# Forgetting attention: chunks of the maxima in front of pairs of weighings

### What does this kernel compute?

```
fq, fk, fv = heads(fq, 8), heads(fk, 8), heads(fv, 8)
log_f = log_sigmoid(f_logit + b_f);  logcum = cumsum(log_f)
# forgetting attention, per block of 128 queries
logits = einsum('bhqd,bhkd->bhqk', qi, k) / sqrt(64)
bias   = where(kpos <= qpos, logcum[q] - logcum[k], -inf)
probs  = softmax(logits + bias);  out = einsum('bhqk,bhkd->bhqd', probs, v)
# latent attention: the same sweep, 8 heads of 96, a mask by chunks of 64, scale 1 / sqrt(96)
```

### Which lines change?

The loop over the weighings of a unit takes them two at a time. Ahead of each two stands the share of the list that stood ahead of either of them. For a list of three, "weigh, C, weigh, C, weigh, C, weigh" becomes "C, weigh, weigh, C, C, weigh, weigh"; a list of four becomes two and two, one of five two and three, one of six three and three. The order within the list, and everything on the other engines, stays.

```
             extra = beside[divmod(i, UNITS)]
-            for b in range(UNIT):
-                for x in extra[len(extra) * b // UNIT:len(extra) * (b + 1) // UNIT]:
+            for b in range(0, UNIT, 2):
+                for x in extra[len(extra) * b // UNIT:len(extra) * (b + 2) // UNIT]:
                     score_chunk(x)
-                weigh(i, b)
+                for k in range(2):
+                    weigh(i, b + k)
```

### What does the profiler show before the change?

One profiled execution on the slowest core, in us unless ns is written; L12 is line 12 of the kernel. 1 busy time (PEld: TensorE's weight loads), 2 busy tenths in 40 slices (PEclk: granted clock), 3 DMA queues, 4 the chain that ended last, 5 costly groups with the idle time before them and its releaser, 6 DMA issues.

```text
span 665.7 us, 10608 instructions; the slowest of 8 cores (661.7 to 665.7 us)
## 1 busy us (share of the span) xinstructions
PE 642.2 (96%) x4022; PEld 559.0 (84%) x4022; DVE 488.8 (73%) x892; ACT 320.2 (48%) x525; POOL 113.6 (17%) x89
## 2 busy tenths in 40 slices
PE   4989999999999999999999999999999999999995
PEld 4879998989989897788888867678899999999994
DVE  5699988889777895788888687668666555555554
ACT  5565355555444663554434334333465444444443
POOL 1236414524434115710000011000000000000000
PEclk9999999999999999899999999999999999999998
DMA  7883523534523229444552132204557655555521
GB/s 187 239 233 118 152 75 89 144 89 96 135 92 117 81 65 220 106 112 105 119 128 65 45 115 64 64 1 114 171 189 235 191 186 187 188 189 188 191 95 63
DMA packets 71219, 87.22 MB, mean 131 GB/s; under 512 B 37368, under 2 KB 55736, under 8 KB 70520
## 3 DMA queue, kind: packets, MB, share of 16 engines
q1 hardware_dynamic: 70881, 86.03, 45.8%
q10 hardware_dynamic: 288, 0.52, 0.2%
HBM read 72.77 MB, written 13.80 MB: 130 GB/s over the span
## 4 chain that ended last, share of the span: by engine, by line
PE 87%; DVE 6%; DMA 4%; ACT 2%; issue 1%; SPq 0%; DVEq 0%; ACTq 0%
PE psum L2063 30%; PE psum L249 28%; PE psum L1705 5%; PE psum L1719 5%; PE psum L1430 4%; PE psum L1359 2%; DMA k_work_raw<-x_own_t 2%; PE psum L1403 2%; PE psum L1405 2%; PE psum L1351 2%; PE psum L1360 2%; PE psum L783 1%; PE psum L778 1%; PE psum L776 1%; DMA k_latt<-w_kv 1%; DVE f_part_max L1280 1%
## 5 line engine op out<-in xcount | busy, mean ns | idle before, releaser
L249 PE MATMUL psum<-k_work_hi,p_wk_hi 128*128 128x256 f32 x320 | 90.4, 282 | 3.3 <-DVE p_wk_lo L551 3.3
L249 PE MATMUL psum<-k_work_lo,p_wk_hi 128*128 128x256 f32 x320 | 89.8, 281 | 0.0
L249 PE MATMUL psum<-k_work_hi,p_wk_lo 128*128 128x256 f32 x320 | 89.7, 280 | 0.0
L1936 DVE TENSOR_TENSOR c_w_lo<-k_w_raw,c_w_hi 128x1024 fp32r<-128x1024 f32 x48 | 58.5, 1222 | 31.3 <-ACT c_w_hi L1844 31.2
L249 PEld LDWEIGHTS psum<-k_work_hi,p_wk_hi 128*128 128x128 f32 x320 | 60.4, 189 | 5.6 <-DVE p_wk_lo L551 5.3
L249 PEld LDWEIGHTS psum<-k_work_lo,p_wk_hi 128*128 128x128 f32 x320 | 60.1, 188 | 0.2
L249 PEld LDWEIGHTS psum<-k_work_hi,p_wk_lo 128*128 128x128 f32 x320 | 60.2, 188 | 0.0
L249 PE MATMUL psum<-k_value_hi,k_work_lo 128*128 128x512 f32 x128 | 50.9, 398 | 0.0
L249 PE MATMUL psum<-k_value_hi,k_work_hi 128*128 128x512 f32 x128 | 50.7, 396 | 0.0
L1844 ACT ACTIVATE c_w_hi<-k_w_raw 128x1024 fp32r<-128x1024 f32 x48 | 49.0, 1046 | 1.8 <-DVE k_work_raw L1638 1.1
L2063 PE MATMUL psum<-k_work_hi,c_w_hi 128*128 128x256 f32 x176 | 49.5, 281 | 0.2 <-DVE k_work_lo L1941 0.2
(11 more groups left out here) (286 smaller groups left out, 1883.1 us busy)
## 6 DMA issues: line engine op xcount, KB each, us to landing
k_w_raw<-w_ff SPq DMA_DIRECT2D x64, 512.0 KB, 4.5
k_work_raw<-x_t SPq DMA_DIRECT2D x32, 256.0 KB, 4.0
feat<-k_latt SPq DMA_DIRECT2D x32, 256.0 KB, 2.8
v_dram<-p_raw_rest SPq DMA_DIRECT2D x16, 256.0 KB, 2.7
k_w_raw<-w_o SPq DMA_DIRECT2D x8, 512.0 KB, 5.5
p_raw_rest<-w_kv SPq DMA_DIRECT2D x5, 596.0 KB, 6.7
p_wk_hi<-feat SPq DMA_DIRECT2D x4, 512.0 KB
p_wk_lo<-feat SPq DMA_DIRECT2D x4, 512.0 KB, 6.9
```

The costliest lines, as they stand in the source:

```text
L249: op = nc.tensor.matmul(out, w[i], a[j], start=start and k == 0, stop=stop and k == 2, skip_group_check=shared)
L1936: nc.vector.tensor_tensor(w_lo[i % RING], raw[:, i % RAW, :], w_hi[i % RING].bitcast(F32), ALU.subtract).then_inc(w_ready, 1)
```

### How long did it take before?

| what | value |
|---|---|
| time, median of 3 runs | 668.78 us |
| profiled execution | 667.52 us, span 665.7 us |
| TensorE, whole span | 642.2 us, 96% |
| VectorE, whole span | 488.8 us, 73% |
| TensorE in 268 to 378 us | 107.10 of 110.00 us, granted clock 0.98 |
| VectorE in 268 to 378 us | 88.11 of 110.00 us |
| ScalarE in 268 to 378 us | 48.39 of 110.00 us |

### Did it help?

New time over old: 1.009, so slower.

| what | before | after |
|---|---|---|
| ratio of times, 95% interval | 1 | 1.009 (1.0061 to 1.0119) |
| profiled execution | 667.52 us | 672.38 us |
| span of the slowest core | 665.7 us | 670.5 us |
| spans of the eight cores | 661.7 to 665.7 us | 664.7 to 670.5 us |

The kernel became slower by 0.9%, about 6 us: 668.56 us (median of five) times 1.009 is 674.6 us. The ratio leaves out executions in which a whole die ran at a lower clock; with them the five executions of after had a median of 690.76 us.

A forecast was written before the change was run, and what follows sets the result against it. TensorE (97% busy) and VectorE (80%) were taken as close to full from about 270 to 378 us; 1 to 3 us lost and 0 to 3 us saved summed to plus 1 us, giving 669.5 us, range 664.5 to 674.5.

The forecast's parts named there:

- one more weighing stands behind the waiting chunk: In about 25 units with chunks, two weighings follow the third chunk, not one: 0.05 to 0.1 us each, 1 to 3 us.
- joined weighings give 0 to 3 us back: At about 35 joins, fewer changes between chunks and weighings save under 0.1 us each, 0 to 3 us in all.
- the sum: Whole kernel: the cost of later unit ends and the saving from joins together give plus 1 us, within what runs differ by.
- The strongest way to slower: In some 28 units each pair's second chunk waits a whole 0.69 us reduction: about 19 us, 688 us; over 2% slower 0.03.

### Why was the prediction wrong?

**The time.** Forecast: 669.5 us, no difference that counts, at most 674.5. Measured: slower by 0.9%, about 674.6 us. That the time would stay within 2% held; that it would not move did not.

**The main cause.** A chunk (one or two matmuls whose result VectorE reduces to maxima) may start only when the chunk two before it has been reduced; a weighing (two matmuls on the values) need not wait for that. The loss has two parts of about equal size, and both come from where the chunks stand relative to VectorE's reductions. (1) In each unit the last chunk cannot start before an earlier one is reduced, and with the change more weighings stand behind it; the first unit, with six chunks, waits longer as well. The loop of forgetting attention takes 112.0 us in place of 109.2 on every core whose clock is whole, 2.8 us or 0.4%. (2) The longer waits in the first unit let TensorE's clock fall to its lower level at the start of the loop: on three cores of eight, for 3.4 to 10.2 us, where before it was one core for 3.4 us. Those cores' loops took 113.6 to 116.0 us, and the slowest core sets the time. With the new order in the first unit alone the kernel took 1.0053 times the time of before, although a core with a whole clock lost only 0.6 us (0.1%); with the old order in the first unit alone and the new one everywhere else it took 1.0038 times, with a loop of 111.3 us.

**That one more weighing stands behind the waiting chunk: right.** The prediction said that the third chunk stays where VectorE lets it start, that two weighings stand behind it in place of one, and that this costs 0.05 to 0.1 us a unit and 1 to 3 us in all. Measured: 2.1 us for all units but the first, with that one left in its old order. The size by unit was uneven: 0.04 us where three chunks stand beside wide weighings (208 to 256 columns), 0.13 beside narrow ones (64 columns) in even heads and 0.07 in odd ones, 0.28 in the three units with two transposed rows of maxima and three chunks of latent attention, and one kind of unit even 0.05 shorter. The mechanism shows in the units with two rows: there the last chunk starts 4.0 us into the unit in every order, and the next scores follow 0.72 us later with one weighing behind it, 0.99 with two, and 0.57 with none. With the last chunk of each unit but the first moved behind all weighings, the weighings still joined two by two, the loop took 108.8 us, less than before the change. And with the reductions cut to a quarter of their columns, the units in which no chunk waited any more took the same time in both orders within 0.03 us.

**That joined weighings give 0 to 3 us back: wrong, and this step pulled the sum down to plus 1.** The prediction set a whole alternation of a latent chunk and a weighing (0.68 us) beside four weighings in a row (0.81 us) and put the saving at under 0.1 us for each two set side by side. Neither shows one. Of the 0.68 us the weighing takes 0.13, from its start to the chunk's; the four in a row take 0.62 to the start of the next scores, 0.16 each:

```profile
364.50 0.36 PE L1430 MATMUL psum<-p_sums_home,p_wk_hi 128*96 128x112 f32 x2
364.63 0.48 PE L1359 MATMUL psum<-k_lat_hi,k_value_hi 128*128 128x512 f32 x1
...
367.10 0.81 PE L1430 MATMUL psum<-p_sums_home,p_wk_hi 128*96 128x64 f32 x8
367.72 0.34 PE L1403 MATMUL psum<-p_wk_hi,k_work_hi 67*128 67x192 f32 x1
```

Measured over whole units in which no chunk waits (with the reductions cut to a quarter of their columns), the new order is between 0.03 us shorter and 0.02 longer. With the term at zero the sum would have been plus 1 to 3 us.

**The first unit: left out.** It was counted like the others, at 0.05 to 0.1 us. It holds six chunks, now three and three, so that in each three the last one waits for the first one's reduction (TensorE idle for 0.70 and 0.57 us, 0.27 at most before): 8.42 us in place of 7.61, 0.8 us alone.

**The clock: not in the sum at all, and the largest term that failed.** The prediction had no term for a falling clock; it cost about 3 of the 6 us. The trace of before had the sign of it: the granted clock was 0.80 in 268 to 276 us on the slowest core, core 7, and 1.00 there on the seven others. It was the one stretch of the loop in which any core's clock fell, and the change put more idle time into just that stretch. That part (2) comes from the first unit is shown by the two runs that gave the new order to the first unit alone and to all others alone: four cores of eight with half clock, and one. Over all seven profiled kernels it is 10 cores of 24 with the new order in the first unit and 2 of 32 with the old one. Which of the first unit's waits does it, and why on some cores only, stays open. The Trainium skill, in "TensorE: Matmul & The Clock Gate", section "A second HAM failure mode: psum-queue depth-cycling", tells of a bf16 kernel that cycles through PSUM banks, whose short idle times between groups of matmuls come often enough that the clock goes back and forth between its two levels. The traces here agree that short idle times are enough, since none of TensorE's from the start of the loop to the fall was longer than 0.71 us; but the clock fell only once in the loop on each of these cores.

**The strongest way to slower: the right mechanism, too large.** It was that the second chunk of each pair waits for a whole reduction of 0.69 us in some 28 units, 688 us. Such waits did grow: on core 3 the weight loads of chunks stood 11.8 us for reductions where before it was 4.8. But most of that passed while earlier matmuls still ran: TensorE itself stood idle for reductions for 4.0 us in place of 1.5.

**What stays open.** With the reductions cut to a quarter of their columns in both orders, the loop was still 2.1 us longer in the new one (104.8 and 102.7 us). This difference lies in ten units: the first, the three with two rows and three latent chunks, and the six with three narrow chunks. In the new order these ten, and no others, still have a chunk whose weights wait for a reduction (3.6 us in all, 0.5 in the old order). No run took away these waits too, so that their share is read from the rows and not from a run without them.

### What carries over to other kernels?

Where two engines run nearly full and share two buffers, ask first when the last producer of a round can start, and then what stands behind it: work that waits for nothing belongs ahead of it or beside the wait, and each piece moved behind it is added in full. A row for "alternating" against a row for "in a row" is a saving only when the neighbours' time is taken off both, and whole units tell it better than single starts. And look at the granted clock of every core at the start of a stage: here one core's clock already fell, and an order that cost 0.6 us on a core with a whole clock cost 3.5 us (0.53%) of the kernel.

### What did the runs show of the hardware that was not expected?

- TensorE fell to half clock with no idle time longer than 0.71 us before it; with the short reductions in the new order it fell on three cores with none longer than 0.59. On core 0 after the change it was busy for 1.30 of the 2.00 us in which the clock fell; with the new order in the first unit alone, on core 4, for 1.31 of 2.00. But core 3 after the change, with the same waits, was busy for only 1.32 of 2.00 us (268 to 270) at the same place in its loop, and kept its clock. All twelve falls came 4.5 to 7.8 us behind the loop's first scores.
- The same program with the same waits lost nothing on five cores and had half clock for 3.4, 6.8 and 10.2 us on three. Half clock for 10.2 us cost 4.0 us of the loop (116.0 against 112.0), 6.8 us cost 2.9 and 3.4 us cost 1.6.
- With an undisturbed clock the loop repeats within 0.1 us from core to core, so that a gain of 0.4 us by another order could be read from one profile (108.7 to 108.8 us on eight cores, 109.2 to 109.3 on seven) where the times of whole kernels could not show it.
